# Down-projection of a decoder trunk in two groups of twelve FFN chunks in place of six of four

**Profiler page.** The page is one execution under the profiler, slowest core; times in us unless marked ns, Lnnn a source line. Parts: engine busy times, 40 slices in busy tenths (PEclk is TensorE's granted clock), DMA queues, the critical chain, the costliest instruction groups (busy, mean ns, idle before and its releaser), DMA issues.

```text
span 2119.5 us, 28040 instructions; the slowest of 8 cores (2104.0 to 2119.7 us)
## 1 busy us (share of the span) xinstructions
PE 1703.6 (80%) x8804; PEld 784.7 (37%) x8804; DVE 901.0 (43%) x1426; ACT 1032.1 (49%) x1578; POOL 96.3 (5%) x437
## 2 busy tenths in 40 slices
PE   2589795996369789999993789969844979999993
PEld 0245442443124344445441234424311423444441
DVE  0532113458843534443353433234496342433444
ACT  4533347468643444445543421273775445555542
POOL 2020000000000000000001000000000000000000
PEclk9999997998579789999995799979986988999996
DMA  6734332442124323333235320034312542334433
GB/s 211 213 120 138 119 91 59 120 118 58 41 80 125 92 70 114 106 100 107 84 99 155 113 89 1 4 87 129 107 54 63 140 119 76 119 120 119 118 92 119
DMA packets 71280, 216.77 MB, mean 102 GB/s; under 512 B 7856, under 2 KB 14016, under 8 KB 70752
## 3 DMA queue, kind: packets, MB, share of 16 engines
q1 hardware_dynamic: 67856, 199.26, 32.4%
q0 software_dynamic: 3280, 15.72, 2.1%
HBM read 202.76 MB, written 12.19 MB: 101 GB/s over the span
## 4 chain that ended last, share of the span: by engine, by line
PE 71%; DVE 14%; ACT 6%; issue 4%; DMA 4%; DVEq 0%; SPq 0%; POOL 0%; ACTq 0%; POOLq 0%
PE psb L414 47%; PE psb L591 11%; PE psb L852 6%; PE psb L430 3%; DVE BT L736 2%; DVE GT L524 2%; DVE GT L674 1%; DMA yT<-X 1%; DMA X<-xT 1%; DVE H L492 1%; DVE BT L723 1%; DMA WS<-w_ada 1%; DVE BT L724 1%; PE psb L512 1%; ACT SQ L511 1%
## 5 line engine op out<-in xcount | busy, mean ns | idle before, releaser
L414 PE MATMUL psb<-H,WB 128*128 128x512 bf16 (+1 forms) x4000 | 785.0, 356 | 46.0 <-DVE H L492 18.0
L414 PEld LDWEIGHTS psb<-H,WB 128*128 128x128 bf16 x4000 | 365.8, 99 | 455.9 <-issue 105.6
L385 ACT ACTIVATE WB<-WS 128x1024 bf16<-128x1024 f32 (+3 forms) x448 | 391.4, 890 | 179.0 <-PE psb L414 125.1
L591 PE MATMUL psb<-UC,DG 128*128 128x512 bf16 (+1 forms) x1240 | 242.2, 355 | 23.9 <-DVE DG L585 23.9
L504 DVE SCALAR_TENSOR_TENSOR X<-psb,MOD,X 128x512 f32<-128x512 f32 x224 | 166.1, 750 | 126.9 <-PE psb L414 110.7
L818 ACT ACTIVATE UPB<-psb 128x512 bf16<-128x512 f32 (+1 forms) x240 | 123.4, 533 | 190.4 <-PE psb L414 190.4
L857 DVE SCALAR_TENSOR_TENSOR GV<-psb,PV,FT 128x512 bf16<-128x512 f32 (+1 forms) x120 | 78.1, 669 | 311.8 <-PE psb L852 272.1
L414 PE MATMUL psb<-GV,WB 128*128 128x512 bf16 (+1 forms) x960 | 184.7, 355 | 0.0
L591 PEld LDWEIGHTS psb<-UC,DG 128*128 128x128 bf16 x1240 | 113.2, 98 | 144.2 <-issue 34.0
L852 PE MATMUL psb<-UPB,DG 128*128 128x512 bf16 (+1 forms) x720 | 141.6, 348 | 19.8 <-DVE DG L842 19.8
L512 PE MATMUL psb<-SQ,ONES 128*128 128x512 bf16 (+1 forms) x120 | 55.4, 490 | 100.3 <-ACT SQ L511 99.2
(11 more groups left out here) (117 smaller groups left out, 1293.7 us busy)
## 6 DMA issues: line engine op xcount, KB each, us to landing
WS<-w_in SPq DMA_DIRECT2D x104, 512.0 KB, 4.2
WS<-w_up SPq DMA_DIRECT2D x96, 512.0 KB, 4.4
WS<-w_ada SPq DMA_DIRECT2D x48, 512.0 KB, 4.6
WS<-w_dn SPq DMA_DIRECT2D x96, 256.0 KB, 2.8
WS<-w_ro SPq DMA_DIRECT2D x32, 320.0 KB, 4.9
X<-xT SPq DMA_DIRECT2D x17, 512.0 KB, 12.9
yT<-X POOLq DMA_DIRECT2D x17, 512.0 KB, 7.4
WS<-w_co SPq DMA_DIRECT2D x16, 512.0 KB, 4.4
```

The costliest lines, as they stand in the source:

```text
L385: P.op("act", lambda e, ss=ss, sb=sb, kc=kc: e.activation(out=WB[:, sb, 0:kc * 128], in_=WS[:, ss, 0:kc * 128], func=AF.Copy), reads=[("ws ...
L414: P.op("pe", lambda e, b=b, k=k, ct=ct, w=w: e.matmul(PSB[b][:, 0:ct.cn], lhsT=w[:, k, :], rhs=rhs_fn(k, ct), start=(k == 0), stop=(k == k ...
L591: P.op("pe", lambda e, ch=ch, j=j, dsl=dsl, ct=ct, b=b: e.matmul(PSB[b][:, 0:ct.cn], lhsT=DG[:, dsl, j, :], rhs=ct.halo_r(UC, ch, 30, j), ...
```

**Old kernel.**

- time, median of 3 runs: 2106.96 us (2106.79 to 2107.61)
- span of the profiled execution, slowest core (all cores 2104.0 to 2119.7): 2119.5 us
- TensorE matmul busy: 1703.6 us (80%)
- VectorE busy: 901.0 us (43%)
- ScalarE busy: 1032.1 us (49%)
- additions into X, L504 (224 of 128x512, 750 ns each): 166.1 us
- mean busy share of the DMA, GB/s over the span: 32.4% on the main queue, 102

**Computes.**

```python
h = _rmsnorm(x, p["g_norm2"]) * (1 + scale2) + shift2
up = h @ p["w_up"]                                   # 1024 -> 2 * 3072
up, new_ffn_buf = _causal_dwconv(ffn_buf, up, p["w_ffn_dw"], p["b_ffn_dw"])   # width 3
g, v = jnp.split(up, 2, axis=-1)
x = x + gate2 * ((jax.nn.gelu(g) * v) @ p["w_down"])  # 3072 -> 1024
```

**Change tried.** A group now has 12 pairs, so there are two groups a pass. UPB no longer holds two groups of pairs, but a ring of three pairs, and GV holds two groups of 12 chunks. For each output chunk and tile, 12 matmuls are accumulated in a PSUM bank before the addition into X. The down-projection weights of an output chunk come as two slabs of 6 chunks, taken one after the other by proj_multi: the first slab for all tiles, then the second for all tiles. The weights are laid out for that before the launch.

```diff
-GF = 4
+GF = 12
+GH = 6
...
-    UPB = alloc("UPB", [128, 4 * GF, 2 + TP + NS * 10], BF16)
+    UPB = alloc("UPB", [128, 6, 2 + TP + NS * 10], BF16)
     GV = alloc("GV", [128, 2 * GF, NCMAX], BF16)
...
-        src = dram[key[0]][key[1]] if len(key) == 2 else dram[key[0]][key[1], key[2]]
+        src = dram[key[0]][key[1:]]
...
         def ffn_pair_proj(q, i):
-            ub = (q % 2) * 2 * GF
-            ffn_chunk(q, ub + i, q * GF + i)
-            ffn_chunk(q, ub + GF + i, 24 + q * GF + i)
+            ub = 2 * ((q * GF + i) % 3)
+            ffn_chunk(q, ub, q * GF + i)
+            ffn_chunk(q, ub + 1, 24 + q * GF + i)
 
         def ffn_pair(q, i):
-            ub = (q % 2) * 2 * GF
+            ub = 2 * ((q * GF + i) % 3)
             gb = (q % 2) * GF
-            slg, slv = ub + i, ub + GF + i
+            slg, slv = ub, ub + 1
...
             for f in range(8):
-                od = proj(("w_dn", q, f), GF, vr, vk, tiles)
+                od = proj_multi([(("w_dn", q, f, h), GH, h * GH) for h in range(GF // GH)], vr, vk, tiles)
                 for ct, b in od:
                     resid(ct, b, 5, f)
...
-    din("w_dn", [24 // GF, 8, 128, GF * 128])
+    din("w_dn", [24 // GF, 8, GF // GH, 128, GH * 128])
...
-    W_dn = np.ascontiguousarray(wd.reshape(NG, GF, 128, 8, 128).transpose(0, 3, 2, 1, 4)).reshape(NG, 8, 128, GF * 128)
+    W_dn = np.ascontiguousarray(wd.reshape(NG, GF // GH, GH, 128, 8, 128).transpose(0, 4, 1, 3, 2, 5)).reshape(NG, 8, GF // GH, 128, GH * 128)
```

**Outcome.** The edit saved 0.79% of the run time.

The changed kernel takes 2091.03 us (median of 4 runs, 2090.40 to 2092.09) against 2106.89 us before (2106.79 to 2107.61): 15.9 us less, a ratio of 0.9921 with a 95% interval of 0.9909 to 0.9934.

What follows compares the result with a forecast made beforehand. TensorE bounds the kernel where the change acts; removed boundaries give 19.3 us, up to 3 us may not come, a little is added at the first pass's end: 17.5 us taken, 2089.5 us, 8 in 10 between 2084 and 2097.

Steps and rivals of the forecast that it cites:

- Where the gain lies: Inner group boundaries: the change removes four of five in each pass, 4 x 2.28 + 4 x 2.54 = 19.3 us.
- The price of a boundary: From down-projection to next convolution, TensorE loses 2.28 us in the second pass and 2.54 us in the first.
- 0.8 us of its second-pass figure: Second-pass boundary: its matmuls exceed 13.81 us by 0.8 us at granted clock 0.94; this may return in longer stages.
- set aside 3 us: Part of the 19.3 us that may not come, since time lost to the clock may return in the longer stages.
- VectorE's saved work is worth nothing by itself: Two thirds of the down-projection's residual additions go; VectorE is off the path between boundaries, so most of that gains nothing.
- A little more at the end of the first pass: End of the first pass, where VectorE lags: a little gain on top, no size stated.
- The ring does not hold up a projection: Ring of three pairs: no projection held up, since the pair whose place it takes was convolved two pairs earlier.
- The way to a slower kernel: Longer streams, 176 us of matmuls, lower granted clock from 0.94 to 0.8, costing 31 us, about 2120 us; slower: 0.04.

**Why the prediction was right.**

The kernel became 15.9 us faster, 2091.03 us against a forecast of 2089.5, inside the range. The main cause is TensorE's wait, at each group boundary, for the diagonals of the next convolution, which VectorE built only after the additions into X of the down-projection before: with the order of those two alone changed in the old kernel, six groups and all additions kept, the time was 2090.54 us (ratio 0.9913 to the old kernel timed alongside), and with two groups but all the old additions and slabs it was 2091.84 us (0.9914).

- **Where the gain lies: right.** The prediction counted four of five inner boundaries of each pass. On core 5 of each trace TensorE's waits for these diagonals fall from 19.9 us in 12 waits to 6.4 us in 4. The 13.5 us are most of the 16.5 us by which the FFN shortened. Another 1.3 us are the remaining loss at each of the eight boundaries, about 0.16 us, and 1.7 us a convolution behind the first boundary, which took 4.62 us at a mean granted clock of 0.63 and without that wait takes 2.96.
- **The price of a boundary: too high.** The prediction took 2.28 us for the second pass and 2.54 us for the first, 19.3 us in all. It read them on the slowest core of the profile, whose down-projections took 14.62 and 16.32 us where core 5 of the same profile needed 13.98 and 15.76, at a granted clock of 1.00. There a boundary costs 1.63 and 2.01 us, so four of each are 14.6 us; the 4.7 us too much are the 0.64 and 0.56 us more, four times each. The prediction suspected 0.8 us of its second-pass figure, and set aside 3 us (about four times that, though the first pass had a like excess) in case the long streams lost it too. They did not: 192 matmuls took 41.60 us, at a granted clock of 1.00. On core 5 there was simply nothing of it to win. That the total came so near is in part luck: boundaries priced 4.7 us too high were offset by the 3 us set aside for the clock and by the 1.7 us of the slow convolution, which the prediction did not foresee.
- **VectorE's saved work is worth nothing by itself: right.** The prediction gave the additions that fall away no price of their own. VectorE's busy time fell by 107 us. With the old additions put back in the two-group kernel the time was 2091.84 us against 2091.03, within the scatter, and the FFN of both passes took 640.73 us on core 5 against 640.53.
- **A little more at the end of the first pass: right, and given back.** The prediction's sum leaves about 1.2 us for this (17.5 us less the 16.3 that remain of its 19.3). TensorE's wait between the last down-projection and the norm behind it fell from 3.31 to 2.15 us in the first pass, and rose from 1.83 to 2.98 in the second. Both come with the long sums: with two groups but the old short sums the waits are 3.32 and 1.89 us.
- **The ring does not hold up a projection: right.** The prediction expected no wait from keeping three pairs of UPB and not two groups. With that as the only change to the old kernel the time was 2107.57 us, a ratio of 0.9997 (0.9984 to 1.0010).
- **The way to a slower kernel did not happen.** It had the granted clock fall to 0.8 in longer streams of matmuls. On core 5 all four long down-projections kept 1.00, and on the other cores they were as long (46.75 to 46.96 and 41.60 us).

The prediction treated the boundary as something that comes with the group and goes only with it. The trace of before named its cause, an addition ahead of a diagonal in one engine's queue, so it could also be removed by order alone. The Trainium skill says of the queues of ScalarE, VectorE and GpSimd that they are strict FIFO (PSUM — Partial Sum Buffer, section "Engine vs sequencer instructions"); the traces agree, since the diagonals, which need nothing of the down-projection, were built only behind the last addition (at 886.66 us, the addition at 886.45), and TensorE waited 1.84 us for them. Issued ahead of the down-projection, their building began 6.8 us before it did (859.04 and 865.82 us), and no wait was left at that boundary.

**What to carry to other kernels.**

When the busiest engine stops at a stage boundary, look at what its releaser did just before: work that was ready long ago may only have stood behind work that wasn't, and then moving one issue ahead of the other can be worth as much as making the boundaries fewer (16.5 us of the FFN for larger groups, which remove eight of ten waits, and 20.0 us for the order alone, which removes all ten). Price a boundary on a core that runs undisturbed, start to start, against the same stretch without the wait, because the slowest core of a profile can carry time that the change won't touch. Saved busy time of an engine (107 us of VectorE here) need not show in the time; what counted here was the place of that work in the queue.

**What was not expected.**

Behind the first group boundary of the kernel before, the convolution of 18 matmuls took 4.62 us at a mean granted clock of 0.63, between the 1.2 and the 2.4 GHz level, where the next boundary's took 2.96 us at 1.00. TensorE had been busy at 1.00 and then idle for 1.99 us; behind the other boundaries it was idle for 1.84 or 1.47 us and kept 1.00. The same slow convolution stood there on all of cores 4 to 7 of that profile (4.57 to 4.63 us) and on all eight cores of the kernel with only the smaller buffer UPB (4.56 to 4.62 us), and on no core of the changed kernel or of the old one with the diagonals built first (2.95 or 2.96 us behind each inner boundary of the first pass). So the 1.7 us belong to the gain that was timed. Why the clock fell there and not on cores 0 to 3 of the profile of before, which waited as long (1.99 us), stays open.
